# Product-key scores: one 256-column product over high and low keys, halves added by an accumulating transfer

## What was changed

High and low keys lie side by side in one tile. For each token block one product of high queries with 256 columns (high keys, then low keys) and one of low queries with the 128 high keys, added to the first half, take the place of three products of 128 columns. The two halves stay apart in PSUM, so a key column takes two banks instead of one; the banks of scores and of queries are dealt out anew. ScalarE copies 1024 columns per key column instead of 512. GpSimd stores the first half, waits until that has landed, and sends the second half with an accumulating transfer onto it; the counts that readers and the score buffer wait for are doubled.

```diff
--- before.py
+++ after.py
@@ -357,9 +357,9 @@
             place(s, top_space=([P, 2904], F32))
             gelu, = place(s, gelu=([P, RING, DENSE], F32))
             with ExitStack() as t:
-                sk_raw, sk_hi, sk_lo = place(t, sk_raw=([P, 2 * HEADS, NKEYS], F32),
-                                             sk_hi=([P, 2 * HEADS, NKEYS], F32R), sk_lo=([P, 2 * HEADS, NKEYS], F32R))
-                pq_hi, pq_lo, sc = place(t, pq_hi=([P, 2, SEQ], F32R), pq_lo=([P, 2, SEQ], F32R), sc=([P, 2, SEQ], F32))
+                sk_raw, sk = place(t, sk_raw=([P, 2 * HEADS, NKEYS], F32), sk=([P, 2 * HEADS, 2, NKEYS], F32R))
+                pq_hi, pq_lo, sc = place(t, pq_hi=([P, 2, SEQ], F32R), pq_lo=([P, 2, SEQ], F32R),
+                                         sc=([P, 2, NBLK, 2, NKEYS], F32))
             gat, = place(s, gat=([P, GATHERS, D], F32))
             with ExitStack() as t:
                 hotAB, hotG_hi, hotG_lo = place(
@@ -504,7 +504,11 @@
 
         def pq_bank(q):
 
-            return banks[(1, 3, 6, 7)[q]] if q < 4 else banks[2 * (q % 2)]
+            return banks[(1, 3, 6)[q] if q < 3 else (0, 2, 3)[q % 3]]
+
+        def score_bank(c, half):
+
+            return banks[4 + half if c % 2 == 0 else (7, 1)[half] if c == 1 else 6 + half]
 
         def split_product(out_ap, w_h, w_l, x_h, x_l, start, stop):
 
@@ -557,7 +561,7 @@
                     if UNIT_FIRST[k] + 5 == n:
                         _, _, t, h = SEARCHES[k]
                         for p in range(2):
-                            sp.wait_ge(sc_out[p], 16 * (h + 1) if t < 2 else 16 * HEADS)
+                            sp.wait_ge(sc_out[p], 32 * (h + 1) if t < 2 else 32 * HEADS)
                         if k >= 2:
                             sp.wait_ge(now_used, k - 1)
                         sp.dma_start(now[:, k % 2, :, :].rearrange("p s k -> p (s k)"),
@@ -621,8 +625,10 @@
 
             for q in range(N_PQ):
                 pool.wait_ge(sc_done, q + 1)
-                pool.dma_start(sc_dram[:, :, q * NKEYS:(q + 1) * NKEYS].rearrange("t p k -> p t k"),
-                               sc[:, q % 2, :].rearrange("p (t k) -> p t k", t=NBLK)).then_inc(sc_out[q % 2], 16)
+                place_of = sc_dram[:, :, q * NKEYS:(q + 1) * NKEYS].rearrange("t p k -> p t k")
+                pool.dma_start(place_of, sc[:, q % 2, :, 0, :]).then_inc(sc_out[q % 2], 16)
+                pool.wait_ge(sc_out[q % 2], 32 * (q // 2) + 16)
+                pool.dma_start(place_of, sc[:, q % 2, :, 1, :], accum_op=ALU.add).then_inc(sc_out[q % 2], 16)
 
             pool.wait_ge(idx_done, 1)
             for i, (kind, j) in enumerate(ITEMS):
@@ -769,7 +775,7 @@
                 nc.scalar.activation(acc[:, k, :], unit_bank(k), ACT.Identity, scale=gain,
                                      bias=shift).then_inc(h_done, 1)
             act.wait_ge(keys_in, 16)
-            nc.scalar.activation(sk_hi[:, :, :], sk_raw[:, :, :], ACT.Copy).then_inc(sk_hi_done, 1)
+            nc.scalar.activation(sk[:, :, 0, :], sk_raw[:, :, :], ACT.Copy).then_inc(sk_hi_done, 1)
             for q in range(N_PQ + 1):
                 if q < N_PQ:
                     n = FIRST_PQ + q
@@ -782,8 +788,15 @@
                 if q >= 1:
                     act.wait_ge(sc_mm, q)
                     if q >= 3:
-                        act.wait_ge(sc_out[(q - 1) % 2], 16 * ((q - 1) // 2))
-                    nc.scalar.activation(sc[:, (q - 1) % 2, :], banks[4 + (q - 1) % 4], ACT.Copy).then_inc(sc_done, 1)
+                        act.wait_ge(sc_out[(q - 1) % 2], 32 * ((q - 1) // 2))
+                    if q == 2:
+                        for half in range(2):
+                            last = nc.scalar.activation(sc[:, 1, 2 * half:2 * half + 2, :, :], score_bank(1, half).rearrange(
+                                "p (t b k) -> p t b k", t=2, b=2), ACT.Copy)
+                    else:
+                        last = nc.scalar.activation(sc[:, (q - 1) % 2, :, :, :], wide[2 + (q - 1) % 2].rearrange(
+                            "p (t b k) -> p t b k", t=NBLK, b=2), ACT.Copy)
+                    last.then_inc(sc_done, 1)
 
             def gate_exp(t):
                 act.wait_ge(less_done, t + 1)
@@ -1138,7 +1151,7 @@
                     for t in range(NBLK):
                         unit_piece(KT - 3 + k, t, 1)
             dve.wait_ge(sk_hi_done, 1)
-            V.tensor_tensor(sk_lo[:, :, :], sk_raw[:, :, :], sk_hi[:, :, :].bitcast(F32), ALU.subtract).then_inc(sk_done, 1)
+            V.tensor_tensor(sk[:, :, 1, :], sk_raw[:, :, :], sk[:, :, 0, :].bitcast(F32), ALU.subtract).then_inc(sk_done, 1)
 
             def top_first(k):
 
@@ -1735,18 +1748,20 @@
                 if q < N_PQ:
                     n = FIRST_PQ + q
                     pe.wait_ge(lo_done, n + 1)
-                    if q >= 4:
-                        pe.wait_ge(pq_lo_done, q - 1 if q >= 6 else q - 3)
+                    if q >= 6:
+                        pe.wait_ge(pq_lo_done, q - 2)
                     slab(n, n % RING, pq_bank(q), normed, normed_lo, all_k).then_inc(slab_used, 1)
                 for c in ((0, 1) if q == 3 else (2, 3) if q == 4 else (q - 1,)):
                     pe.wait_ge(sk_done, 1)
                     pe.wait_ge(pq_lo_done, c + 1)
-                    if c >= 4:
-                        pe.wait_ge(sc_done, c - 3)
+                    if c >= 2:
+                        pe.wait_ge(sc_done, c - 1)
                     for t in range(NBLK):
-                        toks = slice(t * P, (t + 1) * P)
-                        last = split_product(banks[4 + c % 4][:, toks], pq_hi[:, c % 2, toks], pq_lo[:, c % 2, toks],
-                                             sk_hi[:, c, :], sk_lo[:, c, :], True, True)
+                        toks, at = slice(t * P, (t + 1) * P), t % 2 * 2 * NKEYS
+                        dst = score_bank(c, t // 2)
+                        mm(dst[:, at:at + 2 * NKEYS], pq_hi[:, c % 2, toks], sk[:, c, :, :].rearrange("p b k -> p (b k)"),
+                           start=True, stop=False)
+                        last = mm(dst[:, at:at + NKEYS], pq_lo[:, c % 2, toks], sk[:, c, 0, :], start=False, stop=True)
                     last.then_inc(sc_mm, 1)
 
             def dense(k):
```

## The computation

```python
PEER_HEADS, PEER_NKEYS, PEER_DQ, PEER_TOPK = 8, 128, 256, 16
...
q = (xc @ w_q).reshape(PEER_CHUNK, PEER_HEADS, 2, PEER_DQ // 2)
sc = jnp.einsum('chpd,hpkd->chpk', q, sub_keys).astype(jnp.float32)
top_s, top_i = lax.top_k(sc, K)
cand = top_s[:, :, 0, :, None] + top_s[:, :, 1, None, :]
best_s, best_flat = lax.top_k(cand.reshape(PEER_CHUNK, PEER_HEADS, K * K), K)
...
a = jax.nn.gelu(jnp.einsum('cd,chkd->chk', xc, u_sel), approximate=False) * g
return jnp.einsum('chk,chkd->cd', a, v_sel)
```

## Baseline

| what | us |
|---|---|
| median of 3 runs | 1642.66 (1631.83 to 1647.67) |
| profiled execution, its own time | 1635.15 |
| its span | 1633.3 |
| TensorE busy | 1593.3 (98%) |
| VectorE busy | 1333.5 (82%) |
| ScalarE busy | 739.2 (45%) |
| GpSimd busy | 459.7 (28%) |

### Its profile

One profiled execution on the slowest core, in us unless ns is written; L12 is line 12 of the kernel. 1 busy time (PEld: TensorE's weight loads), 2 busy tenths in 40 slices (PEclk: granted clock), 3 DMA queues, 4 the chain that ended last, 5 costly groups with the idle time before them and its releaser, 6 DMA issues. The chain is left out here.

```text
span 1633.3 us, 26924 instructions
## 1 busy us (share of the span) xinstructions
PE 1593.3 (98%) x9840; PEld 1475.5 (90%) x9840; DVE 1333.5 (82%) x2850; ACT 739.2 (45%) x1298; POOL 459.7 (28%) x319
## 2 busy tenths in 40 slices
PE   6999999999899999999999999999999999999996
PEld 4897766788688999999999999999999999999996
DVE  4534656565678989999999989789999999999897
ACT  5314644442533534676667744433433333333331
POOL 0000000000011050331233243355445545556650
PEclk9999999999999999999999999999999999999998
DMA  4561111123254596998999899999999999999991
GB/s 152 122 203 39 53 52 52 40 90 92 71 150 134 159 355 229 309 338 275 330 309 331 303 380 314 363 410 411 413 411 409 412 412 413 407 412 412 399 410 77
DMA packets 190196, 434.99 MB, mean 266 GB/s; under 512 B 18489, under 2 KB 100609, under 8 KB 189681
## 3 DMA queue, kind: packets, MB, share of 16 engines
q1 hardware_dynamic: 79776, 225.43, 38.1%
q0 software_dynamic: 44080, 161.06, 26.4%
q10 hardware_dynamic: 66208, 46.77, 8.7%
HBM read 378.57 MB, written 54.62 MB: 265 GB/s over the span
## 5 line engine op out<-in xcount | busy, mean ns | idle before, releaser
L502 DVE TENSOR_TENSOR lo<-raw,hi 128x1024 fp32r<-128x1024 f32 x322 | 393.3, 1222 | 97.2 <-ACT hi L498 95.7
L498 ACT ACTIVATE hi<-raw 128x1024 fp32r<-128x1024 f32 x322 | 338.6, 1052 | 132.4 <-PE psS L513 107.4
L511 PE MATMUL psS<-h_lo,hi 128*128 128x368 f32 (+1 forms) x1136 | 384.8, 339 | 0.6 <-DVE h_lo L1133 0.6
L513 PE MATMUL psS<-h_hi,hi 128*128 128x368 f32 (+1 forms) x1136 | 382.0, 336 | 0.0
L512 PE MATMUL psS<-h_hi,lo 128*128 128x368 f32 (+1 forms) x1136 | 379.5, 334 | 0.0
L633 POOL DMA_INDIRECT gat<-in_u_rows,idx x144 | 220.5, 1532 | 401.2 <-DVE gat L1312 238.0
L633 POOL DMA_INDIRECT gat<-in_v_exp,idx x144 | 221.5, 1538 | 200.6 <-DVE gat L1312 121.9
L511 PEld LDWEIGHTS psS<-h_lo,hi 128*128 128x128 f32 x1136 | 213.3, 188 | 5.2 <-DVE r_tok L1125 1.0
L513 PEld LDWEIGHTS psS<-h_hi,hi 128*128 128x128 f32 x1136 | 213.1, 188 | 5.0
L512 PEld LDWEIGHTS psS<-h_hi,lo 128*128 128x128 f32 x1136 | 213.4, 188 | 4.2
L865 ACT ACTIVATE act_hi<-act_t 128x368 fp32r<-128x368 f32 x128 | 65.6, 512 | 280.9 <-DVE act_t L1370 280.9
(11 more groups left out here) (350 smaller groups left out, 2993.9 us busy)
## 6 DMA issues: line engine op xcount, KB each, us to landing
raw<-in_u_exp SPq DMA_DIRECT2D x128, 512.0 KB, 5.9
raw<-in_v_exp SPq DMA_DIRECT2D x128, 512.0 KB, 11.4
gates_dram<-gates ACTq DMA_DIRECT2D x92, 256.0 KB, 6.6
gelu_dram<-gelu ACTq DMA_DIRECT2D x120, 184.0 KB, 5.8
gel_in<-gelu_dram SPq DMA_DIRECT2D x120, 184.0 KB, 12.8
raw<-in_w_merge SPq DMA_DIRECT2D x24, 512.0 KB, 3.5
raw<-in_w_proj SPq DMA_DIRECT2D x18, 512.0 KB, 5.3
gate_even<-gates_dram SPq DMA_DIRECT2D x24, 384.0 KB, 11.2
```

The source lines that it names most:

```text
L498: nc.scalar.activation(hi[:, n % RING, :], raw[:, n % RING, :], ACT.Copy).then_inc(hi_done, 1)
L502: nc.vector.tensor_tensor(lo[:, n % RING, :], raw[:, n % RING, :], hi[:, n % RING, :].bitcast(F32), ALU.subtract).then_inc(lo_done, 1)
L511: nc.tensor.matmul(out_ap, w_h, x_l, start=start, stop=False)
L513: return nc.tensor.matmul(out_ap, w_h, x_h, start=False, stop=stop)
```

## Forecast, written ahead of the run

TensorE was taken to set the pace; shorter steps save 4.1 to 6.8 us over 16 key columns, of which 5 to 6 us survive, with transfers costing nothing. Likeliest 1637 us, range 1626 to 1648.

## Timing with the edit

Slower: a run takes 0.91% more time than it did.

The changed kernel takes 1656.82 us (median of 13 runs, 1647.2 to 1664.44) against 1642.9 us for the kernel before in the same runs (13, 1631.83 to 1650.15). The ratio is 1.0091, 95% interval 1.0068 to 1.0114: slower by 11 to 19 us. The profiled execution took 1655.23 us.

What follows compares the result with a forecast made beforehand.

Steps and rivals of the forecast that it cites:

- the products: TensorE's score products: four of 256 columns and four of 128 instead of twelve shorten a step by 0.26 to 0.43 us.
- the size of a landing: GpSimd's score transfers: each lands in 2.9 us; copy, two issues and two landings make an estimated 8.5 us.
- the wrong loop: Reuse of one score buffer: after two steps, some 13 us, against an estimated 8.5 us for copy, issues and landings.
- The named danger: Score buffer: accumulate lands in 12+ us, ScalarE waits, about 2.5 us lost a step, about 1670 us; over 1% slower: 0.06.

Runs made afterwards that it cites:

- the old products: Kernel before, with its twelve products of 128 columns, each column stored by a plain transfer and then an accumulating one of zeros: 1655.11 us, ratio 1.0062.

## Review

### Why the prediction was wrong

**The main cause.** The forecast was 1637 us, 5 to 6 us less than before; the kernel took 1656.82 us, about 14 us more. In the changed kernel, GpSimd serves all score columns by one chain: store, wait until it has landed, accumulate, next store behind the accumulate. This chain runs at 6.85 us a column from the first column on, and the last accumulate goes out at 559.0 us, where the last store used to go out at 540.5. The next stage starts 11.7 us later. With the accumulating transfer aimed at a tensor that nobody reads and issued without waiting for the store, the same traffic took 1642.64 us, 0.9992 of the kernel before; in the chain it is 1.0091. That difference, about 1.0% or 16 us, is what the chain costs. It takes both, the chain and the accumulating form: with a plain store in the accumulate's place, in the same chain, the ratio was 0.9979.

**Right: the products.** It was forecast that eight products in place of twelve shorten a step by 0.26 to 0.43 us. The step fell from 6.92 to 6.49 us. With the second transfer left out the whole kernel took 0.9953 of the time before (0.992 to 0.9987), some 8 us less, beside the 5 to 6 us forecast.

**The step that failed: the size of a landing.** The prediction gave each of the two landings the 2.9 us of a store in the kernel before, got 8.5 us for the loop over one score buffer (copy, two issues, two landings), and set that against 13 us, after which the buffer is needed again. The loop took 13.8 us. Landings were 4.6 us in the median and up to 8.5: in the round at 496 to 505 us, a store put behind an accumulate landed after about 7.7 us, in the next round after 4.3. Two things were left out. An accumulate was taken for a store: with both in flight and not waiting for each other, the accumulate landed in 6.4 us and the store in 3.0 (medians), and a plain store in the accumulate's place took 3.5. And landings were taken as undisturbed: in the round at 496 to 505 us two slab loads, held up together on SyncE, ran beside the transfers. That these made the round long is read from the timeline.

**The second failure: the wrong loop.** The prediction looked at the reuse of one buffer, two steps long, and not at GpSimd, which handles one column after the other and can do nothing while it waits. With four score buffers instead of two ScalarE's 63.6 us of waits for a buffer vanished and the kernel still took 1655.76 us. A chain of 6.85 us a column looks nearly as fast as the step of 6.49 us, but the stage does not deliver evenly: before, the first four columns were stored in the first ten microseconds and the last two within two, so 15 intervals took 540.5 - 453.1 = 87.4 us. The chain needs 102.7 us for them.

**The named danger.** Its mechanism, ScalarE held at the score buffer and the splits behind it, did occur (63.6 us of such waits), but it was said to need a landing of 12 us and to end at 1670 us. Two landings of 4 to 8 us in series were enough, and taking just that wait away did not help. The ratio of 1.0091 still lies within the 1% to which the prediction gave a chance of 0.89; that is luck, since the reason given for it, landings that nobody waits for, did not hold.

**Accumulate or wait?** The Trainium skill, DMA: Bandwidth & Descriptors, section "Rules for kernel authors", says that an accumulating DMA reads its destination and writes it later with nothing holding the bytes in between, so that one has to wait for the earlier DMA's semaphore. So the wait can't simply be dropped; no run here tried that on the same bytes. The same page of the Trainium skill, section "Anatomy of one DMA — SWDGE (gpsimd) path", gives a transfer from GpSimd as about 2.0 us plus bytes over 436 GB/s, an estimate of 2.6 us for 256 KB. The plain stores before, 2.9 us in the median, lie near it; the accumulates (6.4 us) do not.

**What stays open.** Why the accumulate is slow: with rows four times as long the kernel took 1.005 of the time before (1.002 to 1.008), so the number of packets explains a part at most. Long and short rounds alternate, and slab loads fall into the long ones; that they lengthen them is read from the timeline and was not tried by itself. With plain stores in the same chain GpSimd also waited up to 7.2 us for one, so the long landings are not the accumulate's alone. The two profiled executions differ by 20.1 us in span, of which 11.2 us are there at the last gelu of the next stage; the remainder comes with a slower pace of TensorE in the last stage of that execution, told below, and whether that belongs to the change is open.

### What to carry to other kernels

Before splitting one store into a store and an accumulate, follow the chain that the order of the two forces: store, landing, accumulate, landing, on an engine that can do nothing else meanwhile. Its price is a pace per item, to be set against the burst in which items arrive and not against their mean. Price an accumulating transfer by a row of its own kind; a plain store of the same bytes is no bound for it. If removing a wait only moves it to another engine, as four buffers did here, the wait was a symptom.

### What the runs showed of the hardware

An accumulating transfer of 256 KB in pieces of 512 bytes took 1.33 us to issue and 6.4 us to land in the median, a plain store 0.77 and 3.0 us, side by side in one kernel where neither waited for the other. Where the columns came evenly it was 4.5 us against 2.9.

When TensorE had idled for 6.23 us in the changed kernel, its clock was down. Rows of its timeline, products of 368 columns after that pause:

```profile
544.27 0.55 PE L1762 MATMUL psO<-sk,pq_hi 128*128 128x256 f32 x1 [6.23 <-DVE pq_lo L1351]
...
547.03 0.51 PE L515 MATMUL psS<-h_lo,hi 128*128 128x368 f32 x1
547.34 0.51 PE L516 MATMUL psS<-h_hi,lo 128*128 128x368 f32 x1
...
549.32 0.33 PE L515 MATMUL psS<-h_lo,hi 128*128 128x368 f32 x1
549.49 0.33 PE L516 MATMUL psS<-h_hi,lo 128*128 128x368 f32 x1
```

They started 0.31 us apart and, from 548.8 us on, 0.17: the granted clock of the stretch from 537 to 552 us, in which this lies, was 0.77, a mixture of the two levels of 1.2 and 2.4 GHz. From 544.27 to 548.82 us TensorE did what takes an estimated 2.4 us at the faster pace, so this pause cost about 2.1 us beyond its own length. After a pause of 2.00 us before 489.39 us the clock was down as well, 0.96 and 0.93 in the two stretches from 477 to 507 us. The first and the eleventh product of the slab behind that pause:

```profile
490.33 0.45 PE L515 MATMUL psS<-h_lo,hi 128*128 128x512 f32 x1
...
494.26 0.39 PE L516 MATMUL psS<-h_hi,lo 128*128 128x512 f32 x1
```

Ten products of 512 columns took 3.93 us there, where ten at the 0.235 us of the kernel before take 2.35. By this estimate some 3.7 us of the 11.7 us by which the next stage starts late are the lower clock after the chain's pauses.

In the last stage TensorE ran at two paces, both at a granted clock of 1.00 and without a pause. Windows of the kernel before, then of the changed one:

```profile
1300.00:1400.00 100.00, 100.00 (x606) 99.94 (x605) 93.56 (x130) 38.21 (x53) 52.25 (x36) 1.00 1.03 412
```

```profile
1500.00:1600.00 100.00, 100.00 (x579) 100.00 (x578) 91.10 (x108) 37.98 (x49) 51.07 (x34) 1.00 1.02 399
```

That is 606 or 579 products in 100 us. (In the later window the kernel before made 598, with 0.74 us of pauses.) Of the other kernels, each profiled once, the pace of 579 also came up with the accumulating transfer taken out of the chain, with the old products, and with the longer rows, all of which have an accumulating transfer; it did not with four score buffers, which has one too, nor in the two others without one (the second transfer left out, or a plain store). One execution of each does not show whether the pace follows the change: with the accumulating transfer out of the chain it came up, and the median was that of the kernel before. Its cause is open; it is a reason to compare medians of many runs here and not two profiles.
